# Last layer in two passes over half the sequence, weights unsplit, with one block's down rows fetched in the second pass

### Which function is being tuned?

```python
def second_block(x, ...):
    h = rmsnorm(x, norm1_gain)
    aq, ak, av, mq, mk, mv, mi, mf, mo, gate_a, gate_m = split_columns(h @ w_in)
    aq, ak = partial_rope(rmsnorm(aq, ...), positions), partial_rope(rmsnorm(ak, ...), positions)
    att_b = sliding_window_attention(aq, ak, av, sinks) @ w_branch_attn     # window of 128 tokens
    hm = mlstm_chunkwise(mq, mk, mv, 15 * tanh(i_pre / 15), 15 * tanh(f_pre / 15))
    ml_b = (rmsnorm(hm, ...) * sigmoid(mo)) @ w_branch_mlstm
    x = x + (sigmoid(gate_a) * att_b + sigmoid(gate_m) * ml_b) @ w_out
    return x + peer_ffn(rmsnorm(x, norm2_gain), ...)

def peer_ffn(x, w_query, sub_keys, expert_down, expert_up):        # per block of 128 tokens
    s = einsum(q of 8 heads x 2 halves, sub_keys)                   # 128 scores each
    top 16 of each half, top 16 of their 256 sums -> idx, gate      # 8 heads x 16 = 128 experts per token
    act = gelu(einsum('td,thkd->thk', xb, expert_down[idx]))        # one 4 KB row per token and expert
    return einsum('thk,thkd->td', gate * act, expert_up[idx])       # one more
```

### What was edited?

The last layer runs twice, over tokens 0 to 255 and 256 to 511 (`layer3(r)`). Its weights aren't split: each k step is one plain fp32 matmul of 256 columns, two output tiles share a PSUM bank, and each pass loads all 83 tiles, in four buffers. The mLSTM works on pairs of heads and keeps its state from pass to pass. The first block is chosen for all heads at once, ahead of the gathers, at the start of the second pass; its 128 down gathers and dot products go into the second pass, one at each tick, two once the attention is through. Behind it, 384 downs are spread over 512 ups, in 16 slots, and a step of the later choices comes with every fourth gather until the second block is chosen, and with every eighth from then on.

```diff
-RAW = 2
+RAW = 2
+WHOLE = 4
-GATHER_SLOTS = 15
+W = T // 2
+HB = TB // 2
-PICKED_TOGETHER = (2, 8, 8, 8)
...
+    for r in range(2):
+        for what, name, n0, n in (("at_q", "w_in_2", 0, D), ...
+                                  ("pq", "w_query", 0, D)):
+            plan += tiles_of((what, r), name, n0, n, True)
...
-        if len(landed) < min(m + 4, len(tiles)) and not all(busy):
+        while len(landed) < min(m + WHOLE, len(tiles)) and not all(busy[i] for i in slots_of(len(landed))):
             load_ahead()
...
+    def half_linear(n, x, r, after, lo=6, hi=8):
+        for i in range(0, n // P, 2):
+            bank = o.bank(lo, hi)
+            both = min(2, n // P - i)
+            for c in range(both):
+                m = weights()
+                ...
+                o.add("half_linear", m, at, KT, x, r, c, i + c == 0, bank, landed[m])
+                if tiles[m][3]:
+                    busy[landed[m][0]] = False
+                if c + 1 < both:
+                    o.tick()
+            after(i // 2, bank)
+            o.tick()
...
+    def layer3(r):
+        half_linear(D, "h3", r, rotated(("at_q", r)))
+        half_linear(P, "h3", r, rotated(("at_k", r)))
+        half_linear(P, "h3", r, token_major(("at_v", r)))
+        until(("rotated", ("at_k", r), 0), ("turn", ("at_v", r), 0))
+        o.background(windowed(r))
+        half_linear(D, "h3", r, lambda i, bank: o.add("ml_copy", r, i, bank))
+        half_linear(D, "h3", r, token_major(("ml_v", r)))
+        half_linear(D, "h3", r, sigmoid_of(("mo", r)))
+        until(("windowed", r), ("sigmoid", ("mo", r), 3))
+        ...
+        if r:
+            until(("chosen", 0))
+        o.background(*(in_turn(mlstm, (n, n + 2), r, n) for n in range(2)))
+        half_linear(D, "h3", r, sigmoid_of(("ga", r)))
+        half_linear(D, ("att", r), r, lambda i, bank: o.add("mix_att", r, i, bank))
+        half_linear(D, "h3", r, sigmoid_of(("gm", r)))
+        until(("mlstm", 2, r), ("mlstm", 3, r), ("sigmoid", ("gm", r), 3))
+        half_linear(D, ("hm", r), r, lambda i, bank: o.add("mix_ml", r, i, bank))
+        ...
+        half_linear(D, ("mix", r), r, add_branch)
...
+    ring, held, waiting, fetched = [0, 1, 2, 3, 4, 8, 9, 10], {}, [], [0]
...
+    def early_rows():
+        o.add("early_slots")
+        while ("index", 0) not in seen or ("token_rows", 0) not in seen:
+            yield
+        while downs[0][0] == 0:
+            for _ in range(2 if ("windowed", 1) in seen else 1):
+                if downs[0][0] == 0:
+                    if len(waiting) == len(ring) - 1:
+                        use_down()
+                    next_down()
+            yield
...
+    pace[0] = KT
+    layer3(0)
+    o.background(choose(0), token_rows(0))
+    queries(0)
+    rows_a = early_rows()
+    o.background(rows_a)
+    layer3(1)
+    queries(1)
+    if rows_a in o.running:
+        o.running.remove(rows_a)
     o.drain()
+    o.background(in_turn(choose, range(1, TB)))
+    o.add("settle", "tail")
+    o.add("tail_slots")
+    ring += [s for s in range(8 + EARLY_SLOTS + 6) if s not in ring and s != 5]
+    left, ups = len(downs), TB * P
+    def pace_choice():
+        if fetched[0] % (8 if ("index", 1) in seen else 4) == 0:
+            o.tick()
+    for u in range(ups):
+        j, m = u // P, u % P
+        unit = j * P + m // TOPK * TOPK + TOPK - (TB * P - left)
+        want = min(left, max((u + 1) * left // (ups - 2 * TOPK), unit + TOPK // 2))
+        for _ in range(left):
+            done = left - len(downs)
+            if done >= want or ("index", downs[0][0]) not in seen and done >= unit:
+                break
+            until(("index", downs[0][0]))
+            next_down()
+            pace_choice()
+            ...
+        while waiting and (waiting[0][2] + LAG <= fetched[0] or waiting[0][0:2] < (j, m + TOPK - m % TOPK)):
+            use_down()
+        weigh()
+        while (j, m // TOPK) not in weighed:
+            o.tick()
+            weigh()
+        ...
+        o.add("up", j, m, *fetch("up", j, m), sums[j])
+        pace_choice()
...
+            def half_linear(m, first, end, x, r, c, opens, bank, raw_at):
+                w = raw_tile(raw_at[0], P)
+                ...
+                o = banks[bank[0]][:, W * c:W * c + W]
+                for k in range(first, end):
+                    if opens:
+                        e.wait_ge(*at["x", x, k])
+                    t = mm(o, w[:, k], half_input(x, r, k), k == 0, k == KT - 1)
```

More of the change, by code:

```diff
@@ L125, in bank, with spare, hold, release @@
     def bank(self, lo=0, hi=8):
-        turn = self.turns[lo, hi] = self.turns.get((lo, hi), -1) + 1
-        return self.that_bank(lo + turn % (hi - lo))
+        while True:
+            turn = self.turns[lo, hi] = self.turns.get((lo, hi), -1) + 1
+            b = lo + turn % (hi - lo)
+            if b not in self.held:
+                return self.that_bank(b)
+    def spare(self, lo, hi, n=1):
+        return sum(b not in self.held for b in range(lo, hi)) >= n
+    def hold(self, lo, hi):
+        bank = self.bank(lo, hi)
+        self.held.add(bank[0])
+        return bank
+    def release(self, bank):
+        self.held.discard(bank[0])
     def that_bank(self, b):
@@ L170, in work_order, with slots_of, load @@
     seen = set()
-    def load(kind, what):
-        slot = min((i for i in range(RAW) if not busy[i]), key=lambda i: loaded_at[i])
+    def slots_of(m):
+        return range(WHOLE if tiles[m][3] else RAW)
+    def load(kind, what, slots=range(RAW)):
+        slot = min((i for i in slots if not busy[i]), key=lambda i: loaded_at[i])
         loads[0] += 1
@@ L469, in post @@
             o.add("rope_add", what, i, b)
+            o.release(b)
+            seen.add(("rotated", what, i))
         def evac(i, bank):
@@ L504, in last @@
             o.add("sigmoid_b", what, i)
+            seen.add(("sigmoid", what, i))
         def evac(i, bank):
@@ L509, in sigmoid_of, with mlstm @@
         return evac
[L511 to L522, removed]
+    def mlstm(i, r, lane):
         mine = lambda: o.that_bank(3 * lane)
-        b = mine()
-        o.add("ml_decay", h, lane, b)
+        o.add("ml_decay", i, r, lane, mine())
@@ L526, in mlstm @@
         yield
-        o.add("ml_qk", h, lane, mine())
+        o.add("ml_qk", i, r, lane, mine())
         yield
-        o.add("ml_inter", h, lane, mine())
+        o.add("ml_inter", i, r, lane, mine())
         yield
-        o.add("ml_kw", h, lane, mine())
+        o.add("ml_kw", i, r, lane, mine())
         yield
-        o.add("ml_floor", h, lane, mine())
+        o.add("ml_floor", i, r, lane, mine())
         num, den = o.that_bank(3 * lane + 1), o.that_bank(3 * lane + 2)
-        for j in range(TB):
-            o.add("ml_state", h, lane, j, num, den, mine() if j < TB - 1 else None)
-            if j < TB - 1:
+        for j in range(HB):
+            last = j == HB - 1
+            o.add("ml_state", i, r, lane, j, num, den, None if last and r else mine())
+            if not last:
@@ L575, in scores_of, with choose @@
+    def choose(j):
         for h in range(H):
-            while ("pq", h) not in seen:
+            while ("pq", j // HB, h // 2) not in seen:
+                yield
+            while not o.spare(4, 6):
                 yield
             o.add("scores", j, h, o.bank(4, 6), o.bank(4, 6))
-            seen.add(("scores", j, h))
             yield
-    def choose(j):
-        while j > 1 and ("unit", j - 1, 1) not in seen:
+            for half in range(2):
+                o.add("top_keys", j, h, half)
+            o.add("top_pairs", j, h)
@@ L584, in choose @@
             yield
[L585 to L590, removed]
+        o.add("places", j)
+        for q in range(2):
+            o.add("pick_a", j, q)
+            o.add("pick_b", j, q)
+            yield
+        o.add("expert_index", j)
+        seen.add(("index", j))
+        yield
@@ L591, in choose, with token_rows @@
+        o.add("expert_gates", j)
+        seen.add(("chosen", j))
+    def token_rows(r):
+        for j in range(HB * r, HB * r + HB):
+            for side in range(2):
+                while not o.spare(4, 6):
                     yield
[L592 to L595, removed]
+                o.add("token_rows", j, side, o.bank(4, 6))
                 yield
-            o.add("places", j, first, size)
@@ new lines, in token_rows, with queries, copied, fetch @@
+        seen.add(("token_rows", r))
+    def queries(r):
+        def copied(i, bank):
+            o.add("pq_copy", r, i, bank)
+            seen.add(("pq", r, i))
+        half_linear(D, ("h4", r), r, copied)
+    ring, held, waiting, fetched = [0, 1, 2, 3, 4, 8, 9, 10], {}, [], [0]
+    downs = [(j, m) for j in range(TB) for m in range(P)]
+    sums = {}
+    def fetch(kind, j, m):
+        n = fetched[0]
+        slot = min(ring, key=lambda s: held.get(s, -1))
+        o.add("fetch", kind, j, m, n, slot, held.get(slot))
```

(193 more changed lines are left out.)

858 lines of the change are left out of this document (408 added, 450 removed).

### What does the profiler show before the change?

One profiled execution on the slowest core, in us unless ns is written; L12 is line 12 of the kernel. 1 busy time (PEld: TensorE's weight loads), 2 busy tenths in 40 slices (PEclk: granted clock), 3 DMA queues, 4 the chain that ended last, 5 costly groups with the idle time before them and its releaser, 6 DMA issues.

```text
span 3303.3 us, 27490 instructions
## 1 busy us (share of the span) xinstructions
PE 2675.8 (81%) x9628; PEld 1566.2 (47%) x9628; DVE 1622.8 (49%) x3060; ACT 986.0 (30%) x1796; POOL 1457.4 (44%) x1256
## 2 busy tenths in 40 slices
PE   4888789778898879978999967777778777877778
PEld 2576678556565547754557642222222222222223
DVE  4655654232333243333332177786784478444442
ACT  3543322444454343443324221111111111111111
POOL 1352322222111223311004347777777777777774
PEclk8998899899998989988999989999999999999999
DMA  4322202212100112201013249999999999999997
GB/s 181 114 91 88 92 12 96 64 58 68 35 26 26 45 54 77 64 27 32 20 39 96 77 144 409 409 409 404 409 406 400 409 409 406 405 409 409 409 409 308
DMA packets 183766, 664.52 MB, mean 201 GB/s; under 512 B 20176, under 2 KB 21584, under 8 KB 183504
## 3 DMA queue, kind: packets, MB, share of 16 engines
q0 software_dynamic: 147456, 536.94, 40.9%
q1 hardware_dynamic: 36176, 125.84, 11.6%
HBM read 660.60 MB, written 2.10 MB: 201 GB/s over the span
## 4 chain that ended last, share of the span: by engine, by line
DMA 21%; PE 14%; POOL 8%; DVE 6%; issue 4%; ACT 1%; ACTq 0%; DVEq 0%; POOLq 0%
PE three_banks L899 7%; DMA late_rows<-in_down,p_misc 7%; PE two_banks L899 7%; DMA early_rows<-in_up,p_misc 6%; DMA late_rows<-in_up,p_misc 5%; POOL late_rows L2381 4%; POOL early_rows L2381 4%; DMA early_rows<-in_down,p_misc 3%; DVE late_rows L2309 2%; DVE p_scr L1721 1%; DVE early_rows L2309 1%; DVE p_misc L2275 0%; DMA raw<-in_w_tiles 0%; ACT m_ga L1285 0%; DVE p_misc L2218 0%
## 5 line engine op out<-in xcount | busy, mean ns | idle before, releaser
L2349 POOL TENSOR_TENSOR w_low<-raw,w_high 128x1024 fp32r<-128x1024 f32 (+1 forms) x156 | 384.6, 2466 | 1281.7 <-ACT w_high L1285 1281.5
L899 PE MATMUL three_banks<-late_rows,p_misc 128*128 128x512 f32 x1088 | 537.5, 621 | 164.5 <-DMA late_rows<-in_up,p_misc 127.0
L899 PE MATMUL three_banks<-early_rows,p_misc 128*128 128x512 f32 x960 | 470.6, 618 | 146.0 <-DMA early_rows<-in_up,p_misc 105.5
L899 PE MATMUL two_banks<-x_high,w_high 128*128 128x512 f32 x1168 | 512.3, 439 | 63.2 <-DVE x_low L1721 24.8
L899 PE MATMUL two_banks<-x_low,w_high 128*128 128x512 f32 x1168 | 473.6, 406 | 0.0
L899 PE MATMUL two_banks<-x_high,w_low 128*128 128x512 f32 x1168 | 473.0, 405 | 0.0
L2309 DVE CUSTOM_DVE_ANT_0 late_rows<-late_rows,two_banks 128x1024 f32<-128x1024 f32 x272 | 329.6, 1218 | 225.8 <-DMA late_rows<-in_down,p_misc 225.7
L899 PEld LDWEIGHTS three_banks<-late_rows,p_misc 128*128 128x128 f32 x1088 | 189.1, 191 | 504.6 <-DMA late_rows<-in_up,p_misc 319.2
L2309 DVE CUSTOM_DVE_ANT_0 early_rows<-early_rows,two_banks 128x1024 f32<-128x1024 f32 x240 | 290.9, 1218 | 206.7 <-DMA early_rows<-in_down,p_misc 197.2
L1285 ACT ACTIVATE p_misc<-const,p_misc 128x128 f32<-128x128 f32 x512 | 190.4, 398 | 621.3 <-PE three_banks L899 591.4
L899 PEld LDWEIGHTS three_banks<-early_rows,p_misc 128*128 128x128 f32 x960 | 166.7, 191 | 434.9 <-DMA early_rows<-in_up,p_misc 275.2
(11 more groups left out here) (331 smaller groups left out, 3177.2 us busy)
## 6 DMA issues: line engine op xcount, KB each, us to landing
raw<-in_w_tiles SPq DMA_DIRECT2D x162, 512.0 KB, 3.5
raw<-in_w_ada_T SPq DMA_DIRECT2D x48, 512.0 KB, 4.4
late_rows<-in_down,p_misc POOLq DMA_INDIRECT x272, 14.3
late_rows<-in_up,p_misc POOLq DMA_INDIRECT x272, 14.9
early_rows<-in_down,p_misc POOLq DMA_INDIRECT x240, 13.9
early_rows<-in_up,p_misc POOLq DMA_INDIRECT x240, 14.5
xT<-in_xT SPq DMA_DIRECT2D x1, 2048.0 KB, 11.1
g_q<-in_w_ada_T SPq DMA_DIRECT2D x1, 2048.0 KB, 16.3
```

The source lines that it names most:

```text
L899: return e.matmul(o, l, r, start=start, stop=stop)
L2349: e.tensor_tensor(low, raw_tile(slot, n), high.bitcast(F32), ALU.subtract).then_inc(*pool.done(("weights", m), ("raw_free", slot, use)))
```

### What were the times without the change?

| | us |
|---|---|
| median of 3 runs (lowest to highest) | 3302.22 (3299.71 to 3303.17) |
| the profiled execution's own time | 3305.14 |
| its span in the profile | 3303.3 |
| first row gather issued | 1947.3 |
| linear of the attention's output, first to last matmul | 1633.6 to 1735.6 |
| PE / DVE / ACT / POOL busy over the span | 2675.8 / 1622.8 / 986.0 / 1457.4 |
| row gathers (software queue) | 147,456 packets, 536.94 MB |
| other transfers (hardware queue) | 36,176 packets, 125.84 MB |

### What did the forecast say?

The prediction took PE to bound the last layer and row transfers the stretch after it: start at 1,925 us, plus 1,155 us for 896 gathers, plus 16 us, about 3,095 us, range 3,010 to 3,200 us.

### Faster or slower?

Change in run time: +0.66%.

The changed kernel takes 3,322.84 us (median of 4 runs, 3,322.1 to 3,325.01) against 3,301.58 us for the kernel before in the same comparison: ratio 1.0066, 95% interval 1.0048 to 1.0083. It is 0.7% slower. The profiled execution spans 3,322.9 us.

What follows compares the result with a forecast made beforehand.

Steps and rivals of the forecast that it cites:

- the price of a plain product: Last layer's linears on PE: a plain fp32 product of 512 columns takes about 0.45 us, 0.22 us at 256 columns.
- 155 us less: PE in the last layer: 74 split tiles, each about 3.5 us over the whole sequence where it cost 5.6.
- The doubled reading of weights: Weight loads double to 87 MB: one tile per 1.8 us against 3.5 us to land with four slots; holds in first pass.
- choice, chains and waits add rather than overlap: Second pass with the first block's choice: about 395 us, from DVE about 320 us and DMA 270 us.
- The forecast start of 1,925 us: Start of the row-transfer stretch: from 1,175 us, 340 first pass, 15 between, 395 second pass; 40 us earlier than before.
- 896 gathers at 1.29 us: Stretch bound by row transfers: 128 of 1,024 gathers leave it, the remaining 896 take about 1,155 us.
- From the last issue to the end: End of the kernel, after the last gather is issued: some 16 us.
- The way to slower: Both passes: tiles wait behind gathers, DVE behind dot products, PE idles; over 950 us, end near 3,330 us; slower given 0.05.

### Why was the prediction wrong?

It forecast 3,095 us, 6% faster; the kernel takes 3,323 us, 0.7% slower.

**The main cause: a plain fp32 product costs more on TensorE than the three split ones it replaces, and the last layer is bound by TensorE.** The step that failed is the price of a plain product. The prediction took 0.45 us for one of 512 columns, from a timeline entry of four matmul records in 1.98 us, and 0.22 us at 256 columns. But the profile records each plain fp32 product twice. The profile of the kernel before says so: 1,088 + 960 records for the up gathers, which are 512 ups of two products each; and the one unsplit linear of the kernel before has 128 records in its trace for 64 products. The four records were two products. So 512 columns take 0.86 us against 0.70 us for the three split ones (0.23 us each), and a tile takes 6.9 us over two passes, where 3.5 was forecast and the split one took 5.6. Worked out, the linears went from 74 x 8 x 0.70 + 8 x 8 x 0.86 = 469 us to 164 x 3.46 = 567 us: about 98 us more where the prediction had 155 us less. The runs agree. Ahead of the tail (the stretch from the first gather behind the last layer to the end) TensorE, PE in the profile, was busy for 814 us against 694 before. With the unsplit products alone in the kernel before, the time rose by 57 us in the one execution made. With the last two of the eight k steps of each linear left out of the changed kernel, which takes 143 us off PE and brings the linears to about 425 us, the time fell by 113 us to 3,209 us, 2.9% faster than before. The Trainium skill has a rule for this, in "FP8 and Floating Point Precision", section "TensorE Precision Notes": true FP32 takes four passes through the array. If each pass takes one column in a cycle of 2.4 GHz, which is assumed here, 512 columns would take 4 x 512 / 2.4 GHz = 0.853 us, an estimate from that page; by it the trace agrees, at 0.86 us.

**Halving the width cost nothing in itself.** A record of 256 columns takes 0.216 us, half of 0.43 us at 512. The doubled reading of weights wasn't felt either: none of PE's waits that the profile names in the second pass is for a weight tile, though tiles took 5.1 to 6.7 us to land there (3.6 us in the first pass).

**The second pass: DVE's and the transfers' new work was added up, and it overlaps.** The prediction said that choice, chains and waits add rather than overlap, and took 395 us for this pass with the first block's choice. The two measured 519 us with the dearer products in them. Leaving out all 128 early gathers and their dot products took 140 us of work off DVE in this pass and shortened it by only 42 us (419 to 377); it lengthened the whole by 157 us. The early rows are the part of the change that works. These allowances were too high, and so hid some of the first error: the tail began at 2,079 us, 154 us later than forecast, where the linears alone were mis-sized by 253 us. The forecast start of 1,925 us was also called 40 us earlier than before; the first gather of before is at 1,947 us, so it was 22.

**The tail is 1,244 us, and was put at 1,171.** 896 gathers at 1.29 us assumed that transfers bind from the first gather to the last. Two places break this. With the first block's downs done, the tail opens with ups alone, and each up is four records of 0.43 us, 1.71 us of PE against 1.29 us of transfer. Then POOL stands 22 us for the list of the second block's downs, the first of which is issued 144 us in, at 2,223.5 us. With the second block fetched by the first block's list, ready from the start, the time fell by 30 us. A step of the choice at every second gather in place of every fourth gained nothing (3,323.6 us): POOL then stood 38.8 us for the list. At the end, downs are finished at 3,244 us and the last ups again go at PE's pace, one gather each 1.72 us. From the last issue to the end it is 33 us where the prediction had 16; the kernel before already has 31. What the rest of the tail's loss is stays open. Part of it lies between 2,400 and 2,700 us, where the transfers run at 383 to 393 GB/s (us, PE, PEld, DVE, ACT, POOL, clock, DMA share, GB/s):

```profile
2400.00:2500.00 100.00, 77.89 (x174) 30.19 (x175) 77.96 (x172) 17.03 (x46) 74.05 (x75) 0.91 1.00 383
2500.00:2600.00 100.00, 81.12 (x194) 31.01 (x193) 67.25 (x193) 17.85 (x56) 69.42 (x75) 1.00 1.00 390
2600.00:2700.00 100.00, 80.95 (x169) 29.04 (x168) 58.33 (x88) 19.52 (x47) 77.07 (x76) 1.00 1.00 393
```

Against 409 GB/s that is some 15 us by estimate. The changed kernel without early rows has a tail 80 us longer than the old one for the same 1,024 gathers; its order, the pace of its choices and a lower clock differ together, and no run took them apart.

**The way to slower was named with its size and the wrong mechanism.** It was: both passes over 950 us, about 3,330 us, because tiles wait behind gathers, DVE behind dot products, and half-width chains leave PE idle. The part ahead of the tail took 915 us from 1,164 us on, but with PE busy for 814 of them: it was working, not waiting. That the named time came within 7 us of the measured one is luck.

Of the 132 us by which the tail starts later, 98 are the linears by the sum above and 42 the early rows by their run. That is 8 more than 132; the difference would be what the change saved (no splitting of x and weights) less what it added (eight heads chosen ahead of the first gather instead of two, gate rows twice). These weren't measured apart.

### What carries over to other kernels?

Before taking the time of a product from a timeline, divide the records of a known loop by its count in the code: one instruction of the program can be two of the profile, and here that flipped the sign of the largest term. Splitting fp32 by hand into three rounded products beat the plain fp32 product here, where TensorE is the limit; whether replacing it is free where another engine is the limit wasn't tried. Moving transfers out of a transfer-bound stretch paid here, 157 us for 164 us of transfers, but look at what remains in that stretch: if it is one kind of work only, another engine's price per transfer, or a list that isn't ready, becomes the limit.

### What did the runs show of the hardware?

In the second pass the granted clock of TensorE fell while the engine was busy. From the trace of the changed kernel, in 10 us stretches:

```profile
1900.00:1910.00 10.00, 9.79 (x47) 7.09 (x46) 6.17 (x13) 0.60 (x1) 5.47 (x6) 0.97 0.89 303
1910.00:1920.00 10.00, 9.94 (x34) 6.52 (x34) 0.48 (x1) 0.60 (x1) 0.88 (x1) 0.50 0.37 122
1920.00:1930.00 10.00, 9.94 (x46) 7.67 (x46) 3.16 (x6) 0.60 (x1) 2.61 (x2) 0.84 0.40 124
```

At 1,910 us it is 0.50, the 1.2 GHz level, after a stretch with PE busy for 9.79 of 10 us at 0.97, and 34 records pass where 46 or 47 do beside it. Records differ in width, so here is the same pair of matmuls of 128 columns just before and within the dip:

```profile
1908.06 0.48 PE L1057 MATMUL three_banks<-m_qk,m_state 64*128 64x128 f32 x2
1916.11 0.79 PE L1057 MATMUL three_banks<-m_qk,m_state 64*128 64x128 f32 x2
```

The busy share doesn't show this: the cost is in the time of each record, 0.79 us for the pair against 0.48. Over the second pass the mean is 0.91, over the first 0.95, and 0.95 for the second pass without the early rows. What causes the dips wasn't tried.
